# Conv block: the sixth filter block moves behind the last gated products

## The edit

The filter block of index 5 leaves its place behind the gated group of index 14 (block 7, first half of the tokens) and comes behind the group of index 15 (block 7, second half), ahead of the filter blocks 6 and 7. The table is read by TensorE, ScalarE and VectorE, so all three change their order in the same way; the orders of the copies are not touched.

```diff
         GATED = [(k, th) for th in range(2) for k in range(4)] + [(k, th) for k in range(4, KT) for th in range(2)]
-        CONV_AFTER = {5: (0,), 7: (1,), 8: (2,), 10: (3,), 12: (4,), 14: (5,), 15: (6, 7)}
+        CONV_AFTER = {5: (0,), 7: (1,), 8: (2,), 10: (3,), 12: (4,), 15: (5, 6, 7)}
```

## What the kernel has to compute

```python
def conformer_conv(x, w_in, b_in, conv_w, conv_b, ln_g, ln_b, w_out, b_out):
    a, g = jnp.split(x @ w_in + b_in, 2, axis=-1)
    h = a * jax.nn.sigmoid(g)
    h = lax.conv_general_dilated(          # 31 taps, causal, one filter per channel
        h, conv_w[:, None, :].astype(h.dtype), window_strides=(1,),
        padding=[(CONV_KERNEL - 1, 0)],
        dimension_numbers=("NWC", "WIO", "NWC"),
        feature_group_count=D_MODEL) + conv_b
    h = jax.nn.silu(layer_norm(h, ln_g, ln_b))
    return h @ w_out + b_out
```

## Baseline

| | before |
|---|---|
| median of the timed runs | 2078.84 us |
| the profiled execution, its own time | 2078.92 us |
| its span in the profile | 2076.6 us |
| TensorE busy | 1940.0 us (93%) |
| VectorE busy | 1595.0 us (77%) |
| ScalarE busy | 1062.1 us (51%) |
| mean granted TensorE clock | 0.978 |

### One profiled run, no edit

One profiled execution on the slowest core, in us unless ns is written; L12 is line 12 of the kernel. 1 busy time (PEld: TensorE's weight loads), 2 busy tenths in 40 slices (PEclk: granted clock), 3 DMA queues, 4 the chain that ended last, 5 costly groups with the idle time before them and its releaser, 6 DMA issues. The chain is left out here.

```text
span 2076.6 us, 29907 instructions
## 1 busy us (share of the span) xinstructions
PE 1940.0 (93%) x11041; PEld 1044.8 (50%) x11041; DVE 1595.0 (77%) x1696; ACT 1062.1 (51%) x1403; POOL 531.3 (26%) x353
## 2 busy tenths in 40 slices
PE   6999988799599999999995999969999999999999
PEld 5785446555244444444543555634444444444444
DVE  6866638754899999999987655585797888889876
ACT  6334337723488888888874554484332323332320
POOL 1222100000133333333320000032004556466530
PEclk9999999999799999999997999979999999999999
DMA  6111530051499999999996455346101111111212
GB/s 233 42 41 42 142 72 1 13 225 62 157 414 413 412 414 405 397 398 402 398 369 246 182 169 217 134 137 244 41 5 66 52 54 68 61 61 40 76 45 82
DMA packets 80298, 364.99 MB, mean 176 GB/s; under 512 B 14352, under 2 KB 26896, under 8 KB 47440
## 3 DMA queue, kind: packets, MB, share of 16 engines
q1 hardware_dynamic: 60928, 310.49, 38.3%
q0 software_dynamic: 19280, 53.26, 7.5%
HBM read 338.52 MB, written 37.75 MB: 181 GB/s over the span
## 5 line engine op out<-in xcount | busy, mean ns | idle before, releaser
L435 PE MATMUL ps<-split,xt 128*128 128x512 f16 (+1 forms) x776 | 290.5, 374 | 4.7 <-DVE xt L2170 2.4
L436 PE MATMUL ps<-split,xt 128*128 128x512 f16 (+1 forms) x776 | 290.4, 374 | 0.0
L437 PE MATMUL ps<-split,xt 128*128 128x512 f16 (+1 forms) x776 | 290.2, 374 | 0.0
L651 DVE SCALAR_TENSOR_TENSOR split<-stage,split 128x2048 f16<-128x2048 f32 x128 | 289.5, 2282 | 0.0
L647 ACT ACTIVATE split<-stage 128x2048 f16<-128x2048 f32 x128 | 240.5, 1904 | 90.6 <-PE ps L437 90.6
L1448 POOL TENSOR_TENSOR stage<-stage 128x1024 f32<-128x1024 f32 x48 | 134.1, 2794 | 262.6 <-DVE split L869 259.8
L435 PE MATMUL ps<-xt,split 128*128 128x512 f16 (+1 forms) x528 | 189.0, 358 | 6.8 <-issue 5.1
L437 PE MATMUL ps<-xt,split 128*128 128x512 f16 (+1 forms) x528 | 189.2, 358 | 0.0
L436 PE MATMUL ps<-xt,split 128*128 128x512 f16 (+1 forms) x528 | 189.1, 358 | 0.0
L651 DVE SCALAR_TENSOR_TENSOR arena<-arena 128x2048 f16<-128x2048 f32 x64 | 146.3, 2286 | 0.6 <-ACT arena L647 0.6
L864 ACT ACTIVATE split<-stage 128x1024 f16<-128x1024 f32 x56 | 57.3, 1048 | 143.3 <-PE pt L437 72.9
(11 more groups left out here) (548 smaller groups left out, 4738.2 us busy)
## 6 DMA issues: line engine op xcount, KB each, us to landing
stage<-in_w_gate SPq DMA_DIRECT2D x64, 1024.0 KB, 7.3
stage<-in_w_up SPq DMA_DIRECT2D x64, 1024.0 KB, 7.8
arena<-in_w_down SPq DMA_DIRECT2D x64, 1024.0 KB, 7.9
stage<-in_w_mlp SPq DMA_DIRECT2D x32, 1024.0 KB, 4.9
stage<-in_w_dense_a SPq DMA_DIRECT2D x16, 1024.0 KB, 7.8
arena<-in_conv_taps POOLq DMA_DIRECT2D x22, 640.0 KB, 5.2
stage<-in_w_dense_b SPq DMA_DIRECT2D x12, 1024.0 KB, 11.6
resid<-in_x SPq DMA_DIRECT2D x16, 512.0 KB, 7.0
```

The source lines that it names most:

```text
L435: nc.tensor.matmul(out_ap, lh, rh, start=start, stop=False)
L436: nc.tensor.matmul(out_ap, lh, rl, start=False, stop=False)
L437: return nc.tensor.matmul(out_ap, ll, rh, start=False, stop=stop)
L651: nc.vector.scalar_tensor_tensor(out=wlo(s), in0=wstage(s), scalar=WS, in1=whi(s), op0=ALU.mult, op1=ALU.subtract).then_inc(s_wo[s], 1)
```

## Timing with the edit

Run time stayed within half a per cent, up by 0.19%.

| | before | after |
|---|---|---|
| median of 20 runs each | 2078.72 us | 2083.59 us |
| ratio after / before | | 1.0019, 95% interval 1.0013 to 1.0025 |
| span of the profiled execution | 2076.6 us | 2082.8 us |
| TensorE busy | 1940.0 us | 1943.0 us |
| mean granted TensorE clock | 0.978 | 0.975 |

The change costs 0.19%, which is 3.9 us (2.7 to 5.2 us); the two medians alone are 4.9 us apart, inside the same interval. The busy time of VectorE and ScalarE is the same as before. TensorE's is 3.0 us more, of 6.2 us by which the span of the profiled execution is longer.

A forecast was written before the change was run, and what follows sets the result against it. The prediction took ScalarE's pace to bound the joined filter run: 0.7 us later, plus 0.7 us for taps queued behind row copies, about 1.4 us in all, giving 2080.2 us, range 2077.0 to 2084.6.

The forecast's parts named there:

- The gain that was to come: Last gated group and block 7's rows come 6.6 us forward, so block 7's wait for its rows should go.
- The pace of ScalarE: Twelve-pair filter run: nine pairs with taps at 2.2 us plus a 1.9 us split end filters 0.7 us later.
- the term of 0.7 us for the taps' copies: GpSimd's queue: the last taps' copies wait behind block 7's row copies, adding 0.7 us.
- The half clock: TensorE in the filters: slow-side rival, pauses between pairs may bring half clock, 5 us or more; no separate chance given.

## Review

### Why the prediction was right in kind and short in size

The forecast was 2080.2 us, 1.4 us more than before, in a range of 2077.0 to 2084.6 us; measured were 2083.59 us against 2078.72 us.

**Main cause.** The filter block of index 5 and its four pairs lost the 10 us of gated products that used to follow them. Twelve pairs then ran in one piece, and the raw taps, copied through three buffers, could not be kept ahead: ScalarE waited 2.9 us for them, and behind the pauses TensorE's clock fell to half, which costs 2.1 us by a run with products that nobody reads put into the pauses. With six tap copies landing in places of their own, in the new order, the kernel took 2079.33 us against 2079.24 us before, where the change alone cost 3.9 us (2.7 to 5.2 us); four row copies of block 7 in the same queue came earlier with them, but with those alone moved to another queue the kernel still took 2083.06 us.

**The gain that was to come did come, and did not show in the time.** The prediction brought the last gated group and block 7's rows 6.6 us forward, so that the 3.3 us wait for these rows would go. It went: TensorE's waits in the filters are now for taps. But the end of the filters hung on the preparation of taps, not on rows.

**The pace of ScalarE was right.** Nine pairs with taps at 2.2 us and one weight split of 1.9 us, from a first eviction at 1341.4 us, were to end the filters 0.7 us later than before. With the waits for taps removed by the six places, the last eviction came 0.73 us later than before, counted from a common mark. The first eviction itself came at 1343.03 us in a trace that ran 1.4 us late by then, so at 1341.6 us on the clock of the trace before.

**The step that failed is the term of 0.7 us for the taps' copies; the waits for them measured 2.9 us.** The prediction charged it to the row copies ahead of the last taps in GpSimd's queue. The waits were 0.20, 1.67 and 0.99 us, and only the last of them stood behind the row copies. With those four copies moved to another queue the kernel stayed at a ratio of 1.0020 to before. The larger part came from the three buffers: a copy can start only when VectorE is done with the pair three earlier, and takes 4.1 to 5.6 us to land; behind it come the conversions by ScalarE (1.36 us) and VectorE (1.56 us), which overlap in part. Two of the three buffers were loaded again only after 7.0 and 8.1 us, where three pairs take 3 x 2.2 = 6.6 us. In the old order a round of copies landed while the gated products ran, and the single wait was 0.51 us.

**The half clock was priced as a rival of 5 us or more, and is a term of about 2 us.** After the change the granted clock was 0.50, or 1.2 GHz, from 1366 us, and the last two filters took about 1.6 us each and not 0.8 us. The prediction named it and left it out of its sum. With extra products in the pauses the clock stayed at 1.00, or 2.4 GHz, the stretch was 2.1 us shorter, and the ratio fell from 1.0019 to 1.0011, with overlapping intervals. The waits for taps were as long there, 2.9 us, so the two terms can be told apart. The mean clock of the whole program differs from one execution to the next, but the loss is there at the same mean: at 0.979 the changed kernel took 2082.0 us (mean of 5 of its 20 runs) and the kernel before 2077.3 us (mean of 7 of 30 runs timed on another occasion).

**The sum.** Up to the first output product the change costs 6.1 us by the traces: 0.9 us are left with free tap places, 2.9 us are waits for taps, and 2.1 us half clock, 5.9 us in all; the terms come from three traces, so the fit is no proof. Behind it 1.3 us are regained; which wait gave them back was not followed. The prediction had 1.4 us in all. It gave a chance of 0.74 to a change within 0.2%, and the measured 0.19% is just inside that, with an interval that reaches beyond it. That it came out inside, with the taps' term a quarter of what was measured and the half clock at nothing, is in good part luck.

**What stays open.** In the old order, places of their own for two tap copies made the same stretch 1.8 us shorter in the trace, and the time 0.9993 of before (0.9984 to 1.0003). So the places do not single out the new order, and the three buffers account for only a part of the difference between the orders: 2.6 us of it remain in the traces when both have places.

### What to carry to other kernels

A block of other work between two paced runs does more than hide the engines' backlog: it gives a short ring of staging buffers the time to refill. Before two such runs are joined, the round of the ring (buffer free, issue, landing, conversion) has to be set against what the consumers take per round, and if it is near, the later loads want places that are already free. Here these were in a tile whose last reader had just finished. The Trainium skill, "DMA: Bandwidth & Descriptors", section "Rules for kernel authors", advises to issue a copy early and wait for it late, and the trace agrees: with the first of the late copies issued as soon as the last gated product was done, no wait for taps was left.

### What the runs showed of the hardware

After the change the clock fell to half behind pauses of TensorE in the filters of at most 2.2 us; the two stretches of 2 us before the fall were busy for 0.87 and 0.94 us. The Trainium skill, "TensorE: Matmul & The Clock Gate", section "A second HAM failure mode: psum-queue depth-cycling", tells of a clock that goes back and forth because of frequent short pauses between groups of products, in a kernel that cycles through its PSUM banks; this trace shows such a fall behind short pauses, and no run here tests the cycling. Yet with the taps in places of their own TensorE was busy for only 2.41 us of the 5 us from 1355 us, with a pause of 2.2 us as well, and the clock stayed at 1.00. That pause and the last one before the fall, 2.19 us each, stand behind ScalarE's weight split, and not behind a wait for taps. In the new order the clock fell to half among the filters in all three traces in which ScalarE waited for taps and TensorE had no extra products (2.86, 3.37 and 4.45 us of waits), and stayed at 1.00 up to the last eviction in both with places for the taps. In the old order it fell behind a wait of 3.3 us for block 7's rows, and not behind one of 2.7 us with two tap copies in places. What sets it off was not tried apart.

The copy of one pair's taps (640 KB) landed in 4.1 to 5.6 us in the changed kernel; with up to three of them in flight at once it took 4.2 to 10.5 us, 7.4 us in the median, and still ScalarE waited for none.
